# Waits for groups of input tiles: from every unit of a layer to its first unit, and into the first unit of w2

## The diff under test

`unit_pe` takes a function `arrived` in place of `groups`; it is called ahead of every fourth input tile of the first pass. Only the first unit of a layer gets one (for x_lo), and the first unit of w2 in each quarter gets one for hid_lo, which waits for 4, 8, 12 and 16 hidden tiles in turn; the wait for all sixteen is gone. For this the first four units of each loop are taken out of it, and the first quarter of the MLP out of the loop of quarters. The calls in `side_pe`, `mix_pe` and `odd_pe` are changed in the same way.

```diff
+        def inputs_split(groups):
+            return lambda pe, g: pe.wait_ge(x_lo, groups[g] + 1)
+
-        def unit_pe(pe, w, j, it, hi, lo, cols, groups=None):
+        def unit_pe(pe, w, j, it, hi, lo, cols, arrived=None):
...
                 for k in range(kc):
-                    if groups and (half * kc + k) % 4 == 0:
-                        pe.wait_ge(x_lo, groups[(half * kc + k) // 4] + 1)
+                    if arrived and (half * kc + k) % 4 == 0:
+                        arrived(pe, (half * kc + k) // 4)
...
         def lin_pe(pe, w, groups, cols=T):
-            with pe.Fori(0, w.n // 4) as it:
+            for j in range(4):
+                unit_pe(pe, w, j, 0, XH, XL, cols, inputs_split(groups) if j == 0 else None)
+            with pe.Fori(0, w.n // 4 - 1) as i:
                 for j in range(4):
-                    unit_pe(pe, w, j, it, XH, XL, cols, groups)
-            for u in range(w.n // 4 * 4, w.n):
-                unit_pe(pe, w, u, 0, XH, XL, cols, groups)
+                    unit_pe(pe, w, j, i + 1, XH, XL, cols)
 
         def mlp_pe(pe, w, n, groups):
 
-            with pe.Fori(0, 4) as q:
-                with pe.Fori(0, 4) as it:
+            def hidden_split(q):
+                return lambda pe, g: pe.wait_ge(hid_lo, q * KT + (n * 4 * KT + 4 * g + 4))
+
+            def rounds(q, first, hi, lo, arrived):
+                for j in range(4):
+                    unit_pe(pe, w, first + j, q * 8, hi, lo, T, arrived if j == 0 else None)
+                with pe.Fori(0, 3) as i:
                     for j in range(4):
-                        unit_pe(pe, w, j, q * 8 + it, XH, XL, T, groups)
-                with pe.Fori(0, 4) as it:
-                    pe.wait_ge(hid_lo, q * KT + (n * 4 * KT + KT))
-                    for j in range(4):
-                        unit_pe(pe, w, j + 4 * 4, q * 8 + it, HH, HL, T)
+                        unit_pe(pe, w, first + j, q * 8 + i + 1, hi, lo, T)
+
+            def quarter(q, arrived):
+                rounds(q, 0, XH, XL, arrived)
+                rounds(q, 16, HH, HL, hidden_split(q))
+            quarter(0, inputs_split(groups))
+            with pe.Fori(0, 3) as i:
+                quarter(i + 1, None)
```

More of the change, by code:

```diff
@@ L615, in unit_pe @@
                 buf = (w.chunk + c) % CHUNKS
+                last = half == w.per - 1
                 pe.wait_ge(w_hi, it * (4 * w.per) + (w.chunk + c + 1))
                 for k in range(kc):
-                    if groups and (half * kc + k) % 4 == 0:
-                        pe.wait_ge(x_lo, groups[(half * kc + k) // 4] + 1)
+                    if arrived and (half * kc + k) % 4 == 0:
+                        arrived(pe, (half * kc + k) // 4)
                     h = WH[:, buf, k * P:(k + 1) * P]
@@ L622, in unit_pe @@
                     pe.matmul(bank, h, lo[:, half * kc + k, 0:cols], start=False, stop=False)
-                if half == w.per - 1:
+                if last:
                     pe.wait_ge(ring_used, w.seg.used(j, it))
@@ L628, in unit_pe @@
                     mm = pe.matmul(bank, WL[:, buf, k * P:(k + 1) * P], hi[:, half * kc + k, 0:cols],
-                                   start=False, stop=(half == w.per - 1 and k == kc - 1))
+                                   start=False, stop=(last and k == kc - 1))
                 mm.then_inc(w_used, 1)
@@ L834, in side_pe @@
             for u in range(w.n):
-                unit_pe(pe, w, u, 0, XH, XL, cols, groups)
+                unit_pe(pe, w, u, 0, XH, XL, cols, inputs_split(groups) if u == 0 else None)
                 for i in range(HM):
@@ L997, in units @@
             def units(j, it):
-                unit_pe(pe, w, j, it, XH, XL, T, groups)
+                unit_pe(pe, w, j, it, XH, XL, T, inputs_split(groups) if isinstance(it, int) and it + j == 0 else None)
             def ret(j, h):
@@ L1642, in odd_pe @@
             for u in range(w.n):
-                unit_pe(pe, w, u, 0, XH, XL, T, groups)
+                unit_pe(pe, w, u, 0, XH, XL, T, inputs_split(groups) if u == 0 else None)
                 if u == 1:
```

## The program it belongs to

```python
D_MODEL = 2048
D_FF = 4 * D_MODEL
...
def sq_relu_mlp(xn, w1, w2):
    hid = jax.nn.relu(xn @ w1)
    return (hid * hid) @ w2
```

## The kernel as it stood

| what | before |
|---|---|
| time, median of 3 runs | 3298.29 us (3295.81 to 3300.74) |
| span of the profiled execution | 3288.8 us |
| TensorE matmul busy | 3080.5 us (94%), 23330 instructions |
| VectorE busy | 1810.9 us (55%) |
| ScalarE busy | 1424.8 us (43%) |
| chain that ended last, share of TensorE | 89% |
| mean granted clock of TensorE | 0.966 |
| instruction queues (q8, q14) | 1.20 and 0.29 MB |

### Profiler output for the unedited kernel

How to read it: one execution, slowest core, us unless ns; L and a number is a source line. 1 busy time by engine, 2 the same in 40 slices (tenths; PEclk the granted TensorE clock), 3 DMA queues, 4 the chain that set the end, 5 groups by cost and what they waited for, 6 DMA issues and landing times.

```text
span 3288.8 us, 61325 instructions
## 1 busy us (share of the span) xinstructions
PE 3080.5 (94%) x23330; PEld 2951.0 (90%) x23330; DVE 1810.9 (55%) x2854; ACT 1424.8 (43%) x1969; POOL 55.9 (2%) x103
## 2 busy tenths in 40 slices
PE   7999988798899999999999997889789999999998
PEld 7999985697799999999999995589789999999998
DVE  5554545455655656555566575555565455454553
ACT  4344662356533333333344584455753333333332
POOL 0000000000000000000001000000000000000000
PEclk9999999899999999999999998889989999999999
DMA  6444439745445555455445445444444444444442
GB/s 230 157 154 143 148 131 390 275 152 184 153 166 189 181 173 198 165 194 178 173 169 178 158 142 192 164 166 154 154 167 160 159 160 159 165 162 158 165 154 104
DMA packets 100126, 569.42 MB, mean 173 GB/s; under 512 B 12098, under 2 KB 13250, under 8 KB 46002
## 3 DMA queue, kind: packets, MB, share of 16 engines
q1 hardware_dynamic: 87698, 520.02, 44.9%
q0 software_dynamic: 8864, 39.00, 3.5%
q10 hardware_dynamic: 3456, 8.91, 0.8%
HBM read 552.12 MB, written 15.76 MB: 173 GB/s over the span
## 4 chain that ended last, share of the span: by engine, by line
PE 89%; DVE 4%; DMA 3%; ACT 2%; issue 1%; SPq 0%; DVEq 0%; ACTq 0%; POOL 0%; POOLq 0%
PE ps L621 27%; PE ps L628 27%; PE ps L622 27%; DMA spare<-in_dil_v 3%; PE ps L1041 0%; PE ps L1862 0%; PE ps L2001 0%; DVE x_lo L583 0%; DVE arena L1898 0%; PE ps L1535 0%; PE ps L1852 0%; DVE stats L2075 0%; DVE stats L1882 0%; PE ps L1401 0%; ACT x_hi L577 0%
## 5 line engine op out<-in xcount | busy, mean ns | idle before, releaser
L621 PE MATMUL ps<-x_hi,w_hi 128*128 128x288 f32 (+1 forms) x4560 | 1260.9, 302 | 56.9 <-DVE x_lo L583 29.9
L622 PE MATMUL ps<-x_lo,w_hi 128*128 128x288 f32 (+1 forms) x4560 | 1241.0, 298 | 0.0
L596 ACT ACTIVATE w_hi<-ring 128x1024 fp32r<-128x1024 f32 (+1 forms) x842 | 856.4, 1037 | 875.0 <-PE ps L628 865.5
L604 DVE TENSOR_TENSOR w_lo<-ring,w_hi 128x1024 fp32r<-128x1024 f32 (+1 forms) x842 | 975.0, 1199 | 53.1 <-ACT w_hi L596 53.1
L621 PEld LDWEIGHTS ps<-x_hi,w_hi 128*128 128x128 f32 x4560 | 870.3, 191 | 72.5 <-issue 51.0
L622 PEld LDWEIGHTS ps<-x_lo,w_hi 128*128 128x128 f32 x4560 | 872.6, 191 | 3.3
L628 PE MATMUL ps<-x_hi,w_lo 128*128 128x288 f32 (+1 forms) x4560 | 708.4, 297 | 2.0 <-DVE w_lo L604 2.0
L628 PEld LDWEIGHTS ps<-x_hi,w_lo 128*128 128x128 f32 x4560 | 647.6, 190 | 2.4 <-DVE w_lo L604 2.4
L621 PE MATMUL ps<-hid_hi,w_hi 128*128 128x288 f32 x2048 | 557.1, 297 | 16.0 <-DVE hid_lo L766 16.0
L622 PE MATMUL ps<-hid_lo,w_hi 128*128 128x288 f32 x2048 | 555.1, 297 | 0.0
L621 PEld LDWEIGHTS ps<-hid_hi,w_hi 128*128 128x128 f32 x2048 | 386.5, 189 | 17.8 <-issue 17.8
(11 more groups left out here) (416 smaller groups left out, 2035.9 us busy)
## 6 DMA issues: line engine op xcount, KB each, us to landing
ring<-in_mlp SPq DMA_DIRECT2D x256, 1024.0 KB, 4.9
ring<-in_ev_w_in SPq DMA_DIRECT2D x56, 1024.0 KB, 5.0
ring<-in_od_w_in SPq DMA_DIRECT2D x37, 1024.0 KB, 4.9
ring<-in_w_out SPq DMA_DIRECT2D x32, 1024.0 KB, 4.9
ring<-in_dil_k SPq DMA_DIRECT2D x32, 640.0 KB, 8.9
spare<-in_dil_v SPq DMA_DIRECT2D x32, 640.0 KB, 11.4
ring<-in_mem_w_kv SPq DMA_DIRECT2D x16, 1024.0 KB, 4.9
cmp_pages<-in_cmp POOLq DMA_DIRECT2D x64, 256.0 KB, 2.8
```

The lines of the kernel that those rows point to most:

```text
L596: act.activation(WH[:, (w.chunk + c) % CHUNKS, 0:cw], slot(w.seg, j)[:, half * CH:half * CH + cw], ACT.Copy).then_inc(w_hi, 1)
L604: dve.tensor_tensor(WL[:, (w.chunk + c) % CHUNKS, 0:cw], slot(w.seg, j)[:, half * CH:half * CH + cw], WH[:, (w.chunk + c) % CHUNKS, 0:cw]. ...
L621: pe.matmul(bank, h, hi[:, half * kc + k, 0:cols], start=(half == 0 and k == 0), stop=False)
L622: pe.matmul(bank, h, lo[:, half * kc + k, 0:cols], start=False, stop=False)
```

## Measured

The kernel needs nearly the same time, 0.29% less.

| | before | after |
|---|---|---|
| time, median of 8 runs | 3298.35 us (3291.78 to 3300.74) | 3289.19 us (3283.32 to 3291.10) |
| ratio of the times, 95% interval | | 0.9971 (0.9962 to 0.9981), -9.2 us |
| span of the profiled execution | 3288.8 us | 3289.3 us |
| matmul busy, granted clock | 3080.5 us, 0.966 | 3084.7 us, 0.962 |
| instruction queue q8 | 73 packets, 1.20 MB | 113 packets, 1.85 MB |

What follows compares the result with a forecast made beforehand. The prediction took TensorE to bound the kernel in the MLP, its waits being matmuls end to end except at the start of w2. Removing that hole gave 3298.3 - 17 = 3281 us, range 3277 to 3291 us.

Steps and rivals of the forecast that it cites:

- The wait for all sixteen hidden tiles: At the start of w2, eight times, TensorE waits up to 2.0 us; split in four, all waits should be met.
- What the holes were worth, 17 us: At the eight starts of w2, each hole with its restart costs 2.15 us, together 17 us, all of it gained.
- The waits taken from the later units of w1: In w1, removing them gives nothing: half a unit takes 3.22 us with such waits, 3.21 us in w2 without.
- the copied and lengthened code: In the MLP's loops, no cost was put in the sum, since today's turn of the quarter loop shows no gap.
- The rival that the prediction named: At sixteen new code-loop seams, late instructions add 2.0 us each, giving 3313 us; slower by over 0.2% had chance 0.05.

## Review

### Why the time came out in the range, and not for the reasons given

The change made the kernel 9.2 us faster (3298.35 to 3289.19 us; 5.9 us in a second comparison). The forecast was 17 us, to 3281 us, with 3277 to 3291 as the range. That the range held the time was luck: two errors took opposite sides. Splitting the wait gained more than forecast, and the longer code of the loop of quarters, which was put at nothing, gave most of it back.

**The wait for all sixteen hidden tiles was on the path, and splitting it removed it: right.** Eight waits of 2.0 us, called holes here, stood in TensorE's trace before, none after, and the first hidden matmul now starts 1.07 us after the last w1 pass did.

**What the holes were worth, 17 us: too small.** With the split wait alone, in the old loops, the kernel took 3270.0 us beside 3294.6, 24.5 us less. The forecast took 2.15 us for each hole. A remainder pass is the eight matmuls with remainder weights that end each half of a unit. From the last one of w1 to the first of w2, at the first hole, the trace before has 5.49 us (988.62 to 994.11) where 3.21 is usual: 2.28 us, and 18 us for eight. A further part is TensorE's clock, which the sum left out: after a hole the engine restarted in some places at the lower of its two levels, 1.2 GHz, which stands as 0.50 in the rows. The stretches behind the holes at 991.9 and 2543.1 us in the kernel before show one of each kind (us, PE busy, PEld, DVE, ACT, POOL, granted clock):

```profile
991.90:993.50 1.60, 1.60 (x12) 1.60 (x13) 1.59 (x2) 0.93 (x1) 0.00 (x0) 1.00 0.11 46
993.50:995.10 1.60, 1.60 (x14) 1.60 (x14) 0.77 (x1) 0.00 (x0) 0.00 (x0) 1.00 0.00 0
2543.20:2544.80 1.60, 1.60 (x9) 1.60 (x10) 1.60 (x2) 0.91 (x1) 0.00 (x0) 0.71 0.11 46
2544.80:2546.40 1.60, 1.60 (x9) 1.60 (x8) 0.75 (x1) 0.00 (x0) 0.00 (x0) 0.50 0.00 0
```

The first half of the first w2 unit took 3.31 us in the first case (991.85 to 995.16) and 4.80 us in the second (2543.14 to 2547.94), so a slow restart costs 1.5 us. Two of eight were slow in one trace of the kernel before and one of eight in another, so that the eight places cost 21.2 and 19.6 us there; with the split alone they cost nothing. The remaining 3 to 5 us of the 24.5 are not shown: both traced executions of the kernel before, 3288.8 and 3288.1 us of span, were shorter than its usual run. Two or three more slow restarts in a usual run would account for it (four of eight in a trace of the new loops with the old wait), but no trace of a usual run of the kernel before is there to show it.

**The waits taken from the later units of w1 give nothing: right.** The split alone keeps them all and is the fastest kernel of the study; the remainder passes of w1 are 3.21 us apart with these waits and without.

**That the copied and lengthened code costs nothing: this step failed.** The prediction looked at the turn of the old loop of quarters, from the last unit of w2 back to the first of w1, saw no gap, and concluded that the new one would show none. The old loop holds 8 units of code, the new one 16. With the new loops alone and the old wait kept, the kernel took 3310.9 us, 16.4 us more than before; with both parts of the change it took 3288.4 us where the split alone takes 3270.0. In the trace the cost lies at the two turns of the loop in layer 1, 8.1 and 9.1 us, and 8.0 and 7.0 in a second trace. At the turn of 9.1 us TensorE had 3.86 us without instructions, then 14 matmuls, then 1.21 us without again, and the matmuls between and behind ran at half clock. Blocks of code, 16384 bytes each, were being brought on the instruction queue at just these places. In the four traces with such gaps (two of the changed kernel, one of the new loops alone, one of a loop of 20 units) there are sixteen of them, and in each the first matmul starts 1.2 to 1.8 us after the end of a block's transfer. In layer 0 the same loop turned without a transfer and without a gap.

What ties the cost to the loop's length is that changing the length moves it. With 12 units in the loop no turn had a gap, no block was brought twice, and the kernel took 3272.0 us; with 20 units all four turns of the two layers had one. What stayed in place and what did not can be read from the blocks. The 12 units brought five blocks in the second quarter, where the loop begins, and the 16 units of layer 0 brought six; neither brought any later. The 16 units of layer 1 brought seven and then nine in each later quarter, the 20 units eight and then ten. So a later quarter brings two blocks more than the second quarter; the likely reading, not shown, is that the second quarter finds two in place because the first quarter runs straight into it. By this reading layer 0's loop is an estimated eight blocks, which stayed, and layer 1's is nine, which did not. The Trainium skill, in "Runtime: NRT & Kernel Launch", section "Instruction fetch mechanics", says that a taken branch to a target outside the current window of two pages forces a transfer of the target page before execution can continue. By the same section of the Trainium skill a block is 16 KiB and TensorE holds 128 KiB, an estimated eight blocks. The traces agree with the transfer and the block size, and with eight blocks if the reading above holds; they differ on the two pages, as the loop that brought five blocks turned without a transfer.

The rival that the prediction named was that instructions would come late at sixteen seams between straight code and a loop, 2.0 us each. It did not come: with the seams in w2 kept and only the loop of quarters shortened, no seam showed a gap. Its cause was right and its place wrong: instructions came late at the turn back over the long body, at two places, and at a higher price each.

The parts add up. Alone, the split gains 24.5 us and the new loops lose 16.4, which leaves 8.1 us; together they gained 9.2 and 5.9 us. Of the 18.4 us that the changed kernel lies above the split alone, 16.4 go with the length of the loop (3288.4 to 3272.0 us) and 15.0 to 17.2 stand at the two turns in the traces; the last 2.0 us, for the rest of the new code, are not located. Open stays why one turn has two gaps and another one, and what fills the last 3 to 5 us of the split's gain.

### What to carry to other kernels

Split a wait for a whole set of tiles along the order in which they are used: here that took away eight holes of 2 us each and was worth 24.5 us of 3295. Do it inside the existing loop if the extra waits cost nothing there; copying code and taking units out of loops, to save waits that were met anyway, gave nothing and cost 16.4 us. Before a loop body is lengthened, look whether its code stays in place from one pass of the loop to the next. The instruction queue's packet count on the page is a first hint (73 before, 113 after), but it also grows with code that is brought only once: it was 92 with 12 units in the loop, where no block came twice. The start times of the packets show which it is.

### What was not expected of the hardware

The same loop body, twice in one program, stayed in place in layer 0 (six blocks of 16384 bytes in its second quarter) and was brought anew, nine blocks each time, in the third and fourth quarter of layer 1. That its code starts at another place within a block there is a likely reason, not a shown one. A gap of 3.9 us at a turn was followed by some 9 us at the lower clock with a second gap inside, so that 5.1 us of idle time cost 9.1 us.
